# Longer DMA runs for the branch results and one store for group A, and part of V held in SBUF, in a hybrid attention layer

## The edit

`usc` gets one plane for each branch, so that rows of one branch lie together: a partition of dilation 4 or 16, which holds 4 neighbouring rows, writes them as one run of 4 x 528 = 2112 bytes in place of four runs of 528, and the join reads three runs of 2112 bytes a partition in place of four of 1584. V of dilation 1 and of group A is read from the projection's own tiles `vp`, of which there are now 9 (before 3), and is loaded from DRAM no more; only four of the five chunks of V are stored. Group A's output is gathered in one tile and stored once a window, in rows of 2048 bytes, in place of four stores with rows of 512. To make room, x has 2 buffers (before 3) and `vB` 2 (before 3, and larger).

```diff
-    vsc = nc.dram_tensor("vsc", [5, S, 130], BF16, kind="Internal").ap()
-    usc = nc.dram_tensor("usc", [4, S, 396], F32, kind="Internal").ap()
+    vsc = nc.dram_tensor("vsc", [4, S, 130], BF16, kind="Internal").ap()
+    usc = nc.dram_tensor("usc", [4, 3, S, 132], F32, kind="Internal").ap()
...
-        NXS, NMM, NO, NVP, NSPS, NUS = 3, 3, 4, 3, 3, 4
+        NXS, NMM, NO, NVP, NSPS, NUS = 2, 3, 4, 9, 3, 4
...
-                         in_=vp[t % NVP][:].rearrange("p (c h) d -> p c (h d)", c=5)).then_inc(d_vp[t % NVP], 16)
+                         in_=vp[t % NVP][:, 2:10, :].rearrange("p (c h) d -> p c (h d)", c=4)).then_inc(d_vp[t % NVP], 16)
...
                     dve.wait_ge(d_vp[t % NVP], 16 * (t // NVP))
+                    dve.wait_ge(s_pv, v_used((t - NVP + 1) // 4))
...
+        def v_used(w):
+            return ends[[u for u in of_kind["A"] if units[u][1] == w][0]]
...
-            a["vB"] = [sa("vB%d" % i, [128, 13, 130], BF16) for i in range(3)]
+            a["vB"] = [sa("vB%d" % i, [128, 8, 130], BF16) for i in range(2)]
...
-            v = at["vA"] if kind == "A" else at["vB"][n % 3]
-            lo = T * 512 - (128 if T else 0)
-            sp.dma_start(out=v[:, 0 if T else 1:5, :],
-                         in_=src[lo:(T + 1) * 512, :].rearrange("(u j) d -> j u d", j=128)).then_inc(d, 16)
...
             if kind == "A":
-                sp.wait_ge(s_eva, evA[J])
-                sp.dma_start(out=osc[512 * T:512 * T + 512, 128 * c:128 * c + 128]
-                             .rearrange("(u j) d -> j u d", j=128),
-                             in_=at["osb"][n % 2][:].rearrange("p u h d -> p u (h d)")).then_inc(d_os[n % 2], 16)
+                if J + 1 == ends[u]:
+                    sp.wait_ge(s_eva, evA[J])
+                    sp.dma_start(out=osc[512 * T:512 * T + 512, 0:512].rearrange("(u j) d -> j u d", j=128),
+                                 in_=at["osb"][:].rearrange("p u h d -> p u (h d)")).then_inc(d_os, 16)
                 return
...
-            cols = slice(132 * br, 132 * br + 132)
             if br == 0:
-                dst = usc[c, 512 * T:512 * T + 512, cols].rearrange("(u j) d -> j u d", j=128)
+                dst = usc[c, 0, 512 * T:512 * T + 512, :].rearrange("(u j) d -> j u d", j=128)
             elif br == 1:
-                dst = usc[c, 512 * T:512 * T + 512, cols].rearrange("(j r) d -> j r d", r=4)
+                dst = usc[c, 1, 512 * T:512 * T + 512, :].rearrange("(j r) d -> j r d", r=4)
             else:
-                dst = usc[c, 2048 * T:2048 * T + 2048, cols].rearrange("(j r) d -> j r d", r=16)[
+                dst = usc[c, 2, 2048 * T:2048 * T + 2048, :].rearrange("(j r) d -> j r d", r=16)[
                     :, 4 * q:4 * q + 4, :]
...
-            sp.dma_start(out=at["uj"][jn % 2][:].rearrange("p (t e) d -> p t (e d)", t=4),
-                         in_=usc[c, r0:r0 + 512, :].rearrange("(t j) d -> j t d", j=128)).then_inc(d_uj[jn % 2], 16)
+            sp.dma_start(out=at["uj"][jn % 2][:].rearrange("p (b e) d -> p b (e d)", b=3),
+                         in_=usc[c, :, r0:r0 + 512, :].rearrange("b (p t) d -> p b (t d)", p=128)).then_inc(d_uj[jn % 2], 16)
...
-            sp.dma_start(out=osc[r0:r0 + 512, 512 + 128 * c:640 + 128 * c].rearrange("(t j) d -> j t d", j=128),
+            sp.dma_start(out=osc[r0:r0 + 512, 512 + 128 * c:640 + 128 * c].rearrange("(p t) d -> p t d", t=4),
...
-            v = {"A": at["vA"], "B": at["vB"][n % 3], "C": at["vC"]}[kind]
...
+                    if br == 0:
+                        v = vp[(4 * T + vi[part]) % NVP][:, h if kind == "A" else 2 + 2 * c + h, :]
+                    else:
+                        v = (at["vC"] if kind == "C" else at["vB"][n % 2])[:, vi[part], 65 * h:65 * h + 65]
```

More of the change, by code:

```diff
@@ L106, in mixer @@
         ob = [sj("ob%d" % i, [128, 512], BF16) for i in range(NO)]
-        vp = [sj("vp%d" % i, [128, 10, 65], BF16) for i in range(NVP)]
         wst = [sj("wst%d" % i, [128, 704], F32) for i in range(2)]
@@ L117, in mixer @@
         mkA = sa("mkA", [128, 256], F32)
+        vp = [sa("vp%d" % i, [128, 10, 65], BF16) for i in range(NVP)]
         prep_stack = contextlib.ExitStack()
@@ L484, in mixer @@
         d_qk = {"A": [sem("b_a_qk_loaded")], "B": sems("b_b_qk_loaded", 2), "C": [sem("b_c_qk_loaded")]}
-        d_v = {"A": [sem("b_a_v_loaded")], "B": sems("b_b_v_loaded", 3), "C": [sem("b_c_v_loaded")]}
+        d_v = {"B": sems("b_b_v_loaded", 2), "C": [sem("b_c_v_loaded")]}
         d_mk = sems("b_b_mask_loaded", 2)
@@ L500, in mixer @@
         d_us = sems("b_u_stored", NUS)
-        d_os = sems("b_oa_stored", 2)
+        d_os = sem("b_oa_stored")
         d_uj = sems("b_uj_loaded", 2)
@@ L538, in v_index @@
                 return 4 * q + t, 4 * q + t + 16
-            return (5 + t, 9 + t) if br == 1 else (t, t + 1)
+            return (t, 4 + t) if br == 1 else (t - 1, t)
         def attention_buffers():
@@ L548, in attention_buffers @@
             a["kA"] = sa("kA", [128, 640], BF16)
-            a["vA"] = sa("vA", [128, 5, 130], BF16)
             a["qzC"] = [sa("qzC%d" % h, [128, 2048], BF16) for h in range(2)]
@@ L557, in attention_buffers @@
             a["usb"] = [sa("usb%d" % i, [128, 4, 2, 66], F32) for i in range(NUS)]
-            a["osb"] = [sa("osb%d" % i, [128, 4, 2, 64], F32) for i in range(2)]
+            a["osb"] = sa("osb", [128, 4, 8, 64], F32)
             a["nmA"] = [sa("nmA%d" % i, [128, 4], F32) for i in range(4)]
@@ L633, in sp_load_v @@
             n = nth[u]
+            if kind == "A":
+                return
             nb = len(d_v[kind])
@@ L639, in sp_load_v @@
                 sp.wait_ge(s_pv, ends[of_kind[kind][n - nb]])
-            src = vsc[0 if kind == "A" else 1 + c]
+            src = vsc[c]
             if kind == "C":
@@ L646, in sp_load_v @@
                 return
-            v = at["vA"] if kind == "A" else at["vB"][n % 3]
-            lo = T * 512 - (128 if T else 0)
-            sp.dma_start(out=v[:, 0 if T else 1:5, :],
-                         in_=src[lo:(T + 1) * 512, :].rearrange("(u j) d -> j u d", j=128)).then_inc(d, 16)
[L651 to L655, removed]
+            lo = T * 512 - (512 if T else 0)
+            sp.dma_start(out=at["vB"][n % 2][:, 0 if T else 4:8, :].rearrange("p (b r) d -> p b (r d)", r=4),
+                         in_=src[lo:(T + 1) * 512, :].rearrange("(b j r) d -> j b (r d)", j=128, r=4)
+                         ).then_inc(d, 16)
         def sp_store_pair(J):
@@ L785, in pe_pv @@
             n = nth[u]
-            nb = len(d_v[kind])
-            if J == first_of[u]:
-                pe.wait_ge(d_v[kind][n % nb], (32 if kind == "B" else 16) * (n // nb + 1))
+            if kind == "B" and J == first_of[u]:
+                pe.wait_ge(s_ve, 8 * T + 8)
+            if kind != "A" and J == first_of[u] + (2 if kind == "B" else 0):
+                nb = len(d_v[kind])
+                pe.wait_ge(d_v[kind][n % nb], 16 * (n // nb + 1))
             pe.wait_ge(s_cp, J + 1)
@@ L798, in pe_pv @@
                 for part in parts:
+                    if br == 0:
+                        v = vp[(4 * T + vi[part]) % NVP][:, h if kind == "A" else 2 + 2 * c + h, :]
+                    else:
+                        v = (at["vC"] if kind == "C" else at["vB"][n % 2])[:, vi[part], 65 * h:65 * h + 65]
                     ins = pe.matmul(pv[:, t, :], lhsT=at["PT"][J % 2][:, t, part, :],
-                                    rhs=v[:, vi[part], 65 * h:65 * h + 65], start=(part == parts[0]),
+                                    rhs=v, start=(part == parts[0]),
                                     stop=(part == 1))
@@ L870, in dve_finish_a @@
             dve.wait_ge(s_wa, a)
-            if h == 0 and n >= 2:
-                dve.wait_ge(d_os[n % 2], 16 * (n // 2))
+            if J == first_of[u] and T:
+                dve.wait_ge(d_os, 16 * T)
             dve.tensor_tensor(out=den[:, 0:4], in0=pv[:, :, 64], in1=at["wa"][J % 4][:], op=ALU.add).then_inc(s_den, 1)
@@ L876, in dve_finish_a @@
             dve.wait_ge(s_rden, a)
-            dve.tensor_tensor(out=at["osb"][n % 2][:, :, h, :], in0=pv[:, :, 0:64],
+            dve.tensor_tensor(out=at["osb"][:, :, 2 * c + h, :], in0=pv[:, :, 0:64],
                               in1=den[:, 4:8].unsqueeze(2).broadcast_to([128, 4, 64]), op=ALU.mult).then_inc(s_eva, 1)
         def join_view(jn):
-            return at["uj"][jn % 2][:].rearrange("p (t b h) d -> p t b h d", t=4, b=3)
+            return at["uj"][jn % 2][:].rearrange("p (b t h) d -> p t b h d", t=4, b=3)
         def joined(jn):
-            return at["uj"][jn % 2][:].rearrange("p (t e) d -> p t (e d)", t=4)[:, :, 0:128]
+            return at["uj"][jn % 2][:, 0:8, :].rearrange("p (t h) d -> p t (h d)", t=4)[:, :, 0:128]
         def v3(tile):
-            return tile[:].rearrange("p (t b h) -> p t b h", t=4, b=3)
+            return tile[:].rearrange("p (b t h) -> p t b h", t=4, b=3)
         def dve_join_min(jn):
```

(2 more changed lines are left out.)

## What the kernel has to compute

```python
def dilated_mixture(q, k, v, rel_table):
    for window, dil in ((128, 1), (512, 4), (2048, 16)):
        ...
        o, lse = banded_attention(to_sub(q), to_sub(k), to_sub(v), n_back, bias=bias)
        ...
    w = jax.nn.softmax(jnp.stack(lses, axis=0), axis=0)
    return jnp.sum(w[..., None] * jnp.stack(outs, axis=0).astype(jnp.float32), axis=0)

def reference(x, ...):
    h = rmsnorm(x, g_attn[l])
    proj = jnp.einsum('bsd,de->bse', h, w_in[l]) + b_in[l]
    qa, ka, va, qb, kb, vb = jnp.split(proj, splits, axis=-1)
    ...
    oa = sliding_window_sink_gqa(qa, ka, va, sinks[l]).reshape(B, S, WIDTH_A)
    ob = dilated_mixture(qb, kb, vb, rel_table).reshape(B, S, WIDTH_B)
    mixed = jnp.concatenate([rmsnorm(oa, g_out_a[l]), rmsnorm(ob, g_out_b[l])], axis=-1)
    x = x + jnp.einsum('bse,ed->bsd', mixed, w_o[l])
    h = rmsnorm(x, g_ffn[l])
    act = jax.nn.silu(h @ w_gate[l]) * (h @ w_up[l])
    x = x + act @ w_down[l]
    return rmsnorm(x, g_final)
```

## Where the time went without the edit

| what | value |
| --- | --- |
| time, median of 3 | 4444.5 us |
| the profiled execution's own time | 4442.15 us |
| its span, slowest core (core 4) | 4441.1 us |
| busy share of the span: PE, PEld, DVE, ACT, POOL | 82%, 56%, 44%, 44%, 22% |
| DMA packets, of them under 512 B, under 2 KB | 481759, 120944, 395248 |
| DMA bytes | 538.07 MB, mean 121 GB/s |
| PE busy, 0 to 111 us (weights of the projection) | 111 us long, 50.83 us |
| PE busy, 1999 to 2221 us (attention without projection) | 222 us long, 122.19 us, granted clock 0.55 |
| PE busy, 2221 to 4441 us (output projection and FFN) | 2220 us long, 2113.49 us, granted clock 0.98 |

### One profiled run, no edit

How to read it: one execution, slowest core, us unless ns; L and a number is a source line. 1 busy time by engine, 2 the same in 40 slices (tenths; PEclk the granted TensorE clock), 3 DMA queues, 4 the chain that set the end, 5 groups by cost and what they waited for, 6 DMA issues and landing times.

```text
span 4441.1 us, 95431 instructions; the slowest of 8 cores (4411.8 to 4441.1 us)
## 1 busy us (share of the span) xinstructions
PE 3662.1 (82%) x29023; PEld 2481.0 (56%) x29344; DVE 1964.0 (44%) x6573; ACT 1973.2 (44%) x4490; POOL 961.4 (22%) x1389
## 2 busy tenths in 40 slices
PE   4677677677777777868219999999999999999999
PEld 2344444444444444535117777777777777777776
DVE  2466666666666666757212223222222322322322
ACT  3466666666666666647113223323323322332332
POOL 3222223344333322213540000000000000000000
PEclk9898888888898888856559999999999999999999
DMA  7877878998888888877451101101111111111110
GB/s 203 157 181 170 170 171 202 207 210 218 200 188 174 197 195 192 189 225 181 143 179 39 58 29 58 58 34 53 58 41 47 58 47 40 58 53 35 58 48 20
DMA packets 481759, 538.07 MB, mean 121 GB/s; under 512 B 120944, under 2 KB 395248, under 8 KB 478704
## 3 DMA queue, kind: packets, MB, share of 16 engines
q1 hardware_dynamic: 481264, 531.96, 48.0%
HBM read 355.52 MB, written 176.32 MB: 120 GB/s over the span
## 4 chain that ended last, share of the span: by engine, by line
PE 63%; DMA 12%; SPq 7%; issue 6%; DVE 4%; ACT 4%; POOL 4%; DVEq 0%; ACTq 0%; POOLq 0%
PE pg L1343 28%; PE pm L1357 14%; PE pm L1325 5%; PE sps L764 5%; PE mm L263 5%; PE tpf L779 3%; DMA vsc<-vp 2%; DVE ssb L845 2%; ACT P L969 2%; DMA osc<-osb 2%; DMA kb<-qkt 2%; PE pv L799 1%; DMA mk<-maskb 1%; SPq L610 1%; DMA kC<-qkt 1%
## 5 line engine op out<-in xcount | busy, mean ns | idle before, releaser
L969 ACT ACTIVATE P<-ssb,usb 128x256 bf16<-128x256 f32 (+1 forms) x1536 | 645.0, 486 | 586.0 <-DVE usb L845 558.5
L1426 ACT ACTIVATE sg<-pg 128x256 f32<-128x256 f32 x704 | 268.3, 381 | 1433.0 <-PE pg L1343 1432.5
L1343 PE MATMUL pg<-h2T,Wg 128*128 128x256 bf16 x5632 | 731.1, 273 | 1.3 <-ACT h2T L1412 1.3
L1343 PE MATMUL pg<-h2T,Wu 128*128 128x256 bf16 x5632 | 730.7, 273 | 0.0
L1510 DVE TENSOR_TENSOR actT<-pg,sg 128x256 bf16<-128x256 f32 x704 | 298.7, 424 | 883.7 <-ACT sg L1426 875.9
L1357 PE MATMUL pm<-Wd,actT 128*128 128x512 bf16 x2752 | 604.4, 379 | 3.4
L1343 PEld LDWEIGHTS pg<-h2T,Wg 128*128 128x128 bf16 x5632 | 547.7, 98 | 83.6 <-issue 1.5
L1343 PEld LDWEIGHTS pg<-h2T,Wu 128*128 128x128 bf16 x5632 | 551.5, 98 | 64.1
L779 PE MATMUL tpf<-idb_t,P 128*128 128x128 bf16 x3920 | 358.5, 243 | 169.9 <-ACT PT L862 102.3
L845 DVE CUSTOM_DVE_ANT_0 ssb<-sps,mk 128x256 f32<-128x256 f32 (+1 forms) x1024 | 367.1, 413 | 292.4 <-DMA mk<-maskb 178.1
L779 PEld LDWEIGHTS tpf<-idb_t,P 128*128 128x128 bf16 x3920 | 295.6, 110 | 334.7 <-issue 312.3
(11 more groups left out here) (91 smaller groups left out, 4291.4 us busy)
## 6 DMA issues: line engine op xcount, KB each, us to landing
usc<-usb SPq DMA_DIRECT2D x192, 264.0 KB, 5.4
uj<-usc SPq DMA_DIRECT2D x64, 792.0 KB, 6.6
xt<-x SPq DMA_DIRECT2D x64, 512.0 KB, 7.0
uo<-osc SPq DMA_DIRECT2D x64, 512.0 KB, 4.1
x<-x SPq DMA_DIRECT2D x64, 512.0 KB, 4.2
y<-x SPq DMA_DIRECT2D x64, 512.0 KB, 2.8
qkt<-ob SPq DMA_DIRECT2D x208, 128.0 KB, 5.2
mk<-maskb SPq DMA_DIRECT2D x34, 512.0 KB, 7.3
```

What stands on the lines that cost most here:

```text
L969: ins = act.activation(out=at["P"][J % 3][:, t, lo:256], in_=at["ssb"][(2 * J + pair) % 3][:, t % 2, lo:256], func=AF.Exp, scale=-1.0, bia ...
L1343: ins = pe.matmul(pg[n % NPG][:, w, :], lhsT=W[:, k, f * 128:(f + 1) * 128], rhs=h2T[R % 2][:, k, :], start=(k == 0), stop=(k == 7))
L1426: act.activation(out=sg[n % 2][:], in_=pg[n % NPG][:, 0, :], func=AF.Silu).then_inc(s_sg, 1)
```

## Measured

Change in run time: +0.69%.

The changed kernel takes 4478.19 us (median of 12 runs) against 4442.93 us (12 runs of the kernel before beside it): a ratio of 1.0069, 95% interval 1.0054 to 1.0085. By the ratio it is some 31 us slower, where 150 us less were forecast.

What follows compares the result with a forecast made beforehand. The prediction took the stretch from 111 to 1999 us to be bound by transfers that crowd each other. Savings of 55, 50, 30 and 15 us summed to 150: 4444.5 - 150 = 4295 us, range 4190 to 4400.

Steps and rivals of the forecast that it cites:

- transfers which crowd each other: Between 111 and 1999 us, DMA engines busy 82 to 86% were to bound the stage, causing TensorE's gaps and lowered clock.
- The count of packets and the relief: Between 111 and 1999 us: 140,600 packets fewer of 395,561, freeing 250 to 300 us of every DMA engine's time.
- The sum of 150 us: Whole kernel: savings on V's stores, group A's stores, SyncE's issuing and the rest, taking 4444.5 to 4295 us.
- 55 us for storing V: Chain of waits: storing V held 6.9%, 110 us; with fewer packets and an emptier queue, half was to go.
- 50 for storing group A's output: Chain of waits: group A's stores held 4.5%, 72 us; 50 us were to go, as other waits follow close behind.
- eight transfers fewer in each window: SyncE's issuing: about eight transfers fewer in each of 16 windows, worth some 30 us.
- the last 15 us: The rest of the saving: shorter stores and joins and less clock lost in gaps, put at 15 us.
- The case for the other side: Windows paced by interlocked engine order and last store, plus x-buffer waits: 4480 us; chances 0.21 within 2%, 0.04 slower.
- 1 us for each of 60 tiles: In the case for the other side, two x buffers let ScalarE's squares wait about 1 us for each of 60 tiles.
- The wait for a window's last store: In the case for the other side, this wait stays and, with the interlocked order of engines, paces the window.

## Looking back

### Why the prediction was wrong

**What bounds the stage.** The prediction said that transfers which crowd each other bound the mixer stage, since the DMA engines were busy for 82 to 86% of it, and that TensorE's gaps and lowered clock came of that. That step failed. The DMA share fell to 65 and 71% with nothing gained, TensorE's busy time in the stage (1379 us for 1375) and its clock (0.85 and 0.86 for 0.88 and 0.85) stayed, and a unit's keys landed 5.4 us after their request (median), for 5.2 before. Even with SyncE's new wait out of the way, 30% fewer packets and a DMA share of 73 and 77% gave 87 us. With the branch results' layout alone changed the kernel gained 31 us (ratio 0.9931), half of the 60 that its share of the packets would have given. So crowding is a part of the stage's time, and not what bounds it. What the runs show in its place is a chain through the issuing engine: SyncE issues nearly every load in one program order, TensorE waits at the start of a unit for its keys, and holding SyncE up costs time while the DMA engines have less to do.

**The count of packets and the relief.** These were right: 140,600 packets fewer were forecast and 142,719 came (481759 to 339040 over the whole kernel), and 250 to 300 us of each DMA engine's time were to go and 296 went. It was right, too, that this would not be given back in full.

**The sum of 150 us.** The largest terms, 55 us for storing V and 50 for storing group A's output, came from the 11.4% that these stores held of the chain of waits before, 182 of 1600 us. Both left it, but the time did not follow: the loads of keys and masks rose from 4.9 to 11.0% of it. For eight transfers fewer in each window 30 us were taken. SyncE's issuing fell from 7% to 4% of the whole execution's chain, by these rounded shares an estimated 130 us, and nothing came of that either while SyncE stood in its new wait. The clock, a part of the last 15 us, gave nothing back. With the wait taken out the change gives 87 us in all (ratio 0.9804, interval 0.9773 to 0.9835) for the 150; of its parts only the layout was tried alone.

**What was missed, and the main cause of the measured outcome.** The prediction put the third V buffer that the change gives up at nothing, without a reason. Two V buffers in place of three turned the request for V into a wait: V was asked for 5 jobs ahead of its unit, and the buffer it goes to is read until three jobs after that request. SyncE stood for 171 us in 30 such waits, and the keys, queries and masks of the next unit stood behind it. Requesting V 2 jobs ahead in the changed kernel took all of this wait away and, by the ratios of two chips, 118 us of the time (0.9804 against 1.0069 of the kernel before). Two V buffers alone made the kernel before slower by 81 us (1.0183), and with the later request that cost was nil (0.9993), while the later request with three buffers did nothing (0.9999). So the change lost the 87 us that it gives without the wait, and 31 us more.

**The case for the other side.** It ended at 4480 us, and 4478 was measured, but by luck: it gave the two x buffers as what costs the time, and these alone cost 8 us (1.0017, interval 1.0000 to 1.0034). Its 1 us for each of 60 tiles would also have led to 4504 us and not to 4480, unless something it doesn't name gives 25 back. The wait for a window's last store, which it took to stay, is a small part of the path now: storing V lands in 7.7 us for 13.7. Only that the order in which engines wait for each other paces a window, in general terms, agrees with the runs.

**What stays open.** The wait costs some 118 us in the changed kernel and 81 in the one before; each has an uncertainty of 10 to 16 us, the first figure joins two chips, and the reason for the rest was not tried. Nor was it tried to keep three V buffers in the changed kernel. In it SyncE also waited longer for the projection's output, 179 us for 60, and still 166 with V requested later; what this costs is not known. That SyncE's order of requests paces the rest of a window is read from the trace and not tested: in one window of the kernel before, SyncE issued 22 transfers without a break from 1314.0 to 1332.6 us, those of group A and of a C unit and those of the queries among them, before it came to the keys of the thirteenth job, which started at 1338.2 us. This step, from the twelfth job to the thirteenth, still took 12.1 us with the wait gone, for 14.7 before the change.

### What to carry to other kernels

When a change gives up a buffer, look up every request into it: by how many steps it is ahead, and when the old content is last read. If the request comes first, the issuing engine waits, and what stands behind it in its program pays, even if it has nothing to do with the buffer. Here a later request cost nothing and saved all of it. And a high share of busy DMA engines does not by itself say that they are the limit: ask which request ends the wait, and what made that request late.

### What the runs showed of the hardware

The mean time of one DMA packet on core 4, 111 to 1999 us, worked out from the DMA records of the traces:

```
bytes   before: packets, ns    after: packets, ns
 260         87370   35.8          31178   33.9
 512         51712   35.2          20480   31.0
 528         87762   42.0          31232   40.8
2048         27392  132.0          34945  123.8
2112             0                 29312  111.9
```

A packet of 260 bytes took as long as one of 512. One run of 2112 bytes took 112 ns in place of 4 x 42 = 168, so joining four runs of 528 saved a third of the engines' time on them and not three quarters. The Trainium skill, "DMA: Bandwidth & Descriptors", section "Specifications", puts the smallest transfer at full rate at 512 bytes. The first two rows agree with that: half the bytes took as long. Each size belongs to transfers of its own kind, so that size is not all that differs between the rows.

I had not expected that freeing 296 us of each DMA engine would leave TensorE's granted clock where it was (0.85 and 0.86): its gaps add up to nearly the same, 509 us of 1888 for 512.
